# Moving the norm's apply step into the producing stage, chunk by chunk, and issuing each square one chunk ahead

## The chip, the cores and the metric

The kernel runs on the 8 cores of one Trainium2 chip. Each core takes one prompt of 2048 tokens and 16 of the 128 sample tokens, with all weights; the cores don't exchange data. The metric is the device time in microseconds of the slowest core for one launch.

## The reference, cut to what matters

Four layers, D = 1024 features. Even layers mix tokens by pooling, odd layers by a chunked gMLP; each is followed by a SwiGLU FFN. Before each of the two halves of a layer the stream `x` is normed and modulated:

```
for i in range(DEPTH):
    sh1, sc1, g1, sh2, sc2, g2 = _adaln(c, w_ada[i], b_ada[i])
    h = _rmsnorm(x, norm_mix[i]) * (1 + sc1) + sh1
    ...
    x = x + g1 * out
    h = _rmsnorm(x, norm_ffn[i]) * (1 + sc2) + sh2
    ff = (jax.nn.silu(h @ ffn_w_gate[i]) * (h @ ffn_w_up[i])) @ ffn_w_down[i]
    x = x + g2 * ff
return _rmsnorm(x, norm_final), ...
```

`_rmsnorm` divides by the root of the mean square over the 1024 features. The outputs are the normed stream, the last pooling rows and the normed v rows.

## The kernel before

**Layout.** `xT` holds the stream in fp32 with features on the partitions: 8 chunks `c` of 128 features by 2064 tokens. Tokens are in five blocks, four of 512 (0 to 3) and the 16 sample tokens (`SB`); every stage visits them in `ORDER` = SB, 0, 1, 2, 3 (line 419). `hT` is the normed, modulated input in bf16, `wk` the input of the next projection. PSUM has 8 banks of 512 fp32 columns; `alloc_bank` (line 301) hands them out in turn and passes over banks that are held.

**One engine queue per engine, in program order.** The program lists operations for TensorE, ScalarE, VectorE and the two DMA queues (weights on GpSimd's, the rest on SP's); each engine works its list strictly in order and waits by semaphore for what an operation reads or overwrites (`Plan`, line 46). So the order in which Python calls the helpers sets the order on every engine.

**The norm in two parts.** `norm_a` (line 543) is called for one chunk: ScalarE squares `xT[c]` into one of three `sq` buffers, TensorE multiplies it by a matrix of 1/1024 and adds the chunk into a held bank, so that after chunk 7 the mean square stands on all partitions. `norm_b` (line 563) does a whole block: Ln and Exp on ScalarE give `rstd` (`norm_rstd`, line 554, which also releases the bank), then for each of 8 chunks VectorE multiplies x, the modulation and rstd into one of three `tmp` buffers, and ScalarE adds the shift by an identity activation into `hT`. For the sample block three small VectorE operations and one ScalarE copy take their place. `final_b` (line 961) does the last norm and also transposes on TensorE, copies and sends the output.

**Stages.** Producers of `x` are the loading of the input (`xload_block`, line 506), the output projection of a mixer (`make_outproj`, line 602: per output chunk 8 matmuls of 512 columns) and the last third of the FFN's down projection (`make_down`, line 921: 6 matmuls per output chunk in the third group). After each output chunk the bank is added into `xT` by `x_update` on VectorE (line 590), and then the stage calls `co(oc)`, here `norm_a` of another block, chunk `oc`.

**The pipeline.** `pipeline` (line 395) runs steps; an item with offset `off` works at step `s` on block `ORDER[s-off]`. Before the change the items are, for a pool layer (line 1005), in this order within a step: `norm_b` of the first norm (offset 2), `norm_b` of the second (6), the producer left from the layer before (0) with `norm_a` of the first norm as its co-function (1), `zpool` (3), the output projection (4) with `norm_a` of the second (5). For a gMLP layer (lines 1010 and 1013): `norm_b` (2), the producer (0) with `norm_a` (1), `v_stage` (3); and later `norm_b` (2), output projection (0) with `norm_a` (1). At the end (line 1019): `final_b` (2), then the last down projection (0) with `norm_a` (1). When a pipeline runs dry, a co-function without a producer is run by itself for its 8 chunks. So in a step with all items `norm_b` of block k-2 is listed first, then the producer's chunks for block k, each followed by `norm_a` of block k-1.

**Other stages that the rows touch.** `zpool` (line 701) does four token tiles per block: `zA` (grouped matmuls, evicted half by ScalarE's copy and half by VectorE) and, a tile later, `zB` (band matrices, evicted by VectorE). `v_stage` (line 854) does gMLP's v projection, its layer norm and the spatial mixing. `gate_up` (line 896) is the FFN's first half; its weight tiles come through a ring of 8 slots, and a slot's next load waits for the slot's last reader.

Of the kernel before, what the change touches and what calls it, by code (L numbers as in the profile page):

```python
# [9 lines left out]
AF = mybir.ActivationFunctionType  # L10
ALU = mybir.AluOpType
# [158 lines left out]
def build_program(cfg):  # L170
# [224 lines left out]
    def pipeline(items, order, per_step=None):  # L395
        n = len(order)
        max_off = max(max(it[1], it[3] if len(it) > 2 else 0) for it in items)
        for step in range(n + max_off):
            if per_step is not None:
                per_step()  # L400
            for it in items:
                fn, off = it[0], it[1]
                jj = step - off
                has_fn = 0 <= jj < n
                if len(it) > 2:
                    co_fn, co_off = it[2], it[3]
                    jc = step - co_off
                    has_co = 0 <= jc < n
                    if has_fn and has_co:
                        fn(order[jj], (lambda c, bb=order[jc]: co_fn(bb, c)))  # L410
                    elif has_fn:
                        fn(order[jj], None)
                    elif has_co:
                        for c in range(8):
                            co_fn(order[jc], c)
                elif has_fn:
                    fn(order[jj])
# [88 lines left out]
    def xload_block(b, co=None):  # L506
        if b == SB:
            q = xl["n"] % 2
            xl["n"] += 1
            DMA("sync", stg[q][0:NS, :], xs[:, :], "xin%d" % q, w=bstg[q])  # L510
            bk = alloc_bank()
            for c in range(8):
                tr(ps[:, bk, c * 16:(c + 1) * 16], stg[q][0:NS, c * 128:(c + 1) * 128], ident[0:NS, 0:NS],
                   r=bstg[q] + [bCST], w=[PSB[bk]])
            VCOPY(xT[:, :, SEQ:SEQ + NS], ps[:, bk, 0:128].rearrange("p (c n) -> p c n", c=8),
                  r=[PSB[bk]], w=[X[c][SB] for c in range(8)])
            if co is not None:
                for c in range(8):
                    co(c)
            return  # L520
        for ti, tt in enumerate(range(4 * b, 4 * b + 4)):
# [20 lines left out]

    def norm_a(key, b, c):
        col0, n = blocks[b]
        if c == 0:
            bk = alloc_bank()
            nst[(key, b)] = bk
            held_banks.add(bk)
        bk = nst[(key, b)]
        q = nxt("sq", 3)  # L550
        ACT(sq[:, q, 0:n], xT[:, c, col0:col0 + n], AF.Square, r=[X[c][b]], w=[SQ[q]])
        mm(ps[:, bk, 0:n], ones_m[:, :], sq[:, q, 0:n], c == 0, c == 7, r=[SQ[q], bONES], w=[PSB[bk]])

# [9 lines left out]
    def norm_b(i, wh, pool_layer, b):  # L563
        par = i % 2
        ada_need(i, 3 * wh + 1)
        col0, n = blocks[b]
        rq = norm_rstd((i, wh), b)
        MSH = MODB[par][3 * wh]
        for c in range(8):
            tq = nxt("tq", 3)  # L570
            A = Amod[:, par, wh, c, :]
            sh = mod[:, par, (3 * wh) * 8 + c, :]
            if b != SB:
                STT(tmp[:, tq, 0:n], xT[:, c, col0:col0 + n], A[:, 0:1], rstd[:, rq, 0:n], ALU.mult, ALU.mult,
                    r=[X[c][b], AMOD[par][wh], RSTD[rq]], w=[TMP[tq]])
                ACT(hT[:, c, 16 + col0:16 + col0 + n], tmp[:, tq, 0:n], AF.Identity,
                    r=[TMP[tq], MSH], w=[H[c][b]], bias=sh[:, 0:1], scale=1.0)
                if pool_layer and wh == 0 and b == NPB - 1:
                    ACT(hlast[:, c, :], tmp[:, tq, n - 16:n], AF.Identity,
                        r=[TMP[tq], MSH], w=[bHLAST], bias=sh[:, 0:1], scale=1.0)  # L580
            else:
                TT(tmp[:, tq, 0:NS], xT[:, c, col0:col0 + NS], rstd[:, rq, 0:NS], ALU.mult,
                   r=[X[c][b], RSTD[rq]], w=[TMP[tq]])
                TT(tmp[:, tq, 0:NS], tmp[:, tq, 0:NS], A[:, 1:17], ALU.mult,
                   r=[TMP[tq], AMOD[par][wh]], w=[TMP[tq]])
                TT(hs32[:, c, :], tmp[:, tq, 0:NS], sh[:, 1:17], ALU.add,
                   r=[TMP[tq], MSH], w=[bHS32])
                ACOPY(hT[:, c, 16 + SEQ:16 + SEQ + NS], hs32[:, c, :], r=[bHS32], w=[H[c][b]])
# [13 lines left out]
    def make_outproj(i, W2d, src, SRC, m):  # L602
# [3 lines left out]
        def stage(b, co=None):  # L606
# [3 lines left out]
            col0, n = blocks[b]  # L610
            for oc in range(8):
# [280 lines left out]
    def make_ffn(i):  # L892
# [28 lines left out]
        def make_down(grp):  # L921
# [3 lines left out]
            def stage(b, co=None):  # L925
# [3 lines left out]
                col0, n = blocks[b]  # L929
                for oc in range(8):  # L930
# [61 lines left out]
    for i in range(DEPTH):  # L992
        pool_layer = (i % 2 == 0)
        n1a = (lambda b, c, i=i: norm_a((i, 0), b, c))
        n1b = (lambda b, i=i, pl=pool_layer: norm_b(i, 0, pl, b))
        n2a = (lambda b, c, i=i: norm_a((i, 1), b, c))
        n2b = (lambda b, i=i, pl=pool_layer: norm_b(i, 1, pl, b))
# [21 lines left out]
    pipeline([(final_b, 2), (prev_stage, 0, (lambda b, c: norm_a("fin", b, c)), 1)], ORDER)  # L1019
# [80 lines left out]
```

How the kernel before makes its waits and increments, by code:

```python
                def body(engine, e=e):  # L122
                    waited = {}
                    nwait = 0
                    for i, o in enumerate(self.ops[e]):
                        for t in o.deps:
                            if t[0] == "e":
                                name = "E_" + t[1]
                                val = cum[t[1]][t[2]]
                            else:
                                name = "D_" + t[1]
                                val = t[2] if t[2] is not None else self.dmacnt[t[1]]
                            if waited.get(name, 0) < val:
                                engine.wait_ge(sems[name], val)
                                waited[name] = val
                                nwait += 1
                        ins = o.fn(engine)
                        if o.dma is not None:
                            ins.then_inc(sems["D_" + o.dma], 16)
                        elif sig[e][i]:
                            ins.then_inc(sems["E_" + e], 1)
                    if e == "sync":
                        for sname in final_waits:
                            if sname in self.dmacnt:
                                engine.wait_ge(sems["D_" + sname], self.dmacnt[sname])
                    stats[e] = (len(self.ops[e]), nwait)
```

## Time and profile before

| what | value |
|---|---|
| median of 2 runs | 3155.39 us (3155.13 to 3155.65) |
| the profiled execution, device time | 3157.01 us |
| its span on the slowest core (6) | 3155.4 us; the other cores 3145.6 to 3154.0 |
| TensorE busy | 2696.8 us, 85% |
| VectorE busy | 1263.4 us, 40% |
| ScalarE busy | 745.4 us, 24% |
| mean granted TensorE clock, core 6 | 0.927 |

The profile is of one execution, on the slowest core; times in it are microseconds from the start of the span unless marked ns. PE is TensorE, DVE VectorE, ACT ScalarE, POOL GpSimd, SP SyncE; L346 is line 346 of the kernel. Many operations have the line of a helper (L346 every matmul, L357 every activation, L376 every scalar_tensor_tensor), so operations are told by their tiles, written out<-in. The device time of the profiled execution is 1.6 us above its span.

### The profile page before, as it was taken

The numbers are of one execution on the slowest core, as the hardware profiler recorded it, in microseconds if no ns is written. First come the engines' busy times: TensorE is split into PE (matmuls) and PEld (weight loads), VectorE is DVE, ScalarE is ACT, GpSimd is POOL, SyncE is SP. The second block draws the span as 40 slices with busy tenths as digits, with TensorE's granted clock in tenths as the row PEclk, the third lists the DMA queues.
The fourth block names the chain that finished last, engine by engine and source line by source line (L and its number), as shares of the span: only waits on it lengthen the run. The fifth ranks groups of instructions, "written<-read, shape, count | busy, mean of one in ns | idle before, by whom it ended". The sixth has DMA issues, their size and how long they took to land.

```text
span 3155.4 us, 47557 instructions; the slowest of 8 cores (3145.6 to 3155.4 us)
## 1 busy us (share of the span) xinstructions
PE 2696.8 (85%) x16698; PEld 1371.8 (43%) x16951; DVE 1263.4 (40%) x2764; ACT 745.4 (24%) x1396; POOL 227.0 (7%) x273
## 2 busy tenths in 40 slices
PE   1467999998778789999976799999867979999987
PEld 1343444444354344444434344444335424444443
DVE  1365232233574433324256523233457442323246
ACT  0444301101440331010144510111253052011122
POOL 2000000100001001010100010101000000000000
PEclk9678999999888899999988899999988989999986
DMA  9824434534105145444401343634312221232202
GB/s 159 147 35 85 54 54 61 81 45 70 21 1 68 14 54 81 54 61 65 69 6 17 48 62 47 85 57 61 54 21 28 28 27 28 28 54 28 34 24 85
DMA packets 247871, 165.54 MB, mean 52 GB/s; under 512 B 5267, under 2 KB 230987, under 8 KB 247610
## 3 DMA queue, kind: packets, MB, share of 16 engines
q0 software_dynamic: 238928, 137.77, 33.1%
q1 hardware_dynamic: 8714, 24.72, 2.4%
q8 instruction: 143, 2.34, 0.3%
q14 instruction: 86, 0.70, 0.1%
HBM read 291.39 MB, written 10.67 MB: 96 GB/s over the span
## 4 chain that ended last, share of the span: by engine, by line
PE 80%; ACT 7%; DVE 5%; issue 4%; DMA 3%; DVEq 0%; ACTq 0%; POOL 0%; SPq 0%; POOLq 0%
PE ps L346 78%; ACT hT L357 4%; PE ps L349 2%; DMA wsl<-w_ada 2%; DMA arena<-xp 1%; ACT rstd L357 1%; DVE tmp L376 1%; ACT sq L357 1%; DVE wk L376 1%; DVE tmp L366 1%; DVE small L786 0%; ACT small L357 0%; DVE small L784 0%; DVEq L134 0%; DVE hs L366 0%
## 5 line engine op out<-in xcount | busy, mean ns | idle before, releaser
L346 PE MATMUL ps<-hT,wsl 128*128 128x512 bf16 (+1 forms) x7533 | 1366.1, 337 | 9.1 <-issue 0.9
L346 PE MATMUL ps<-wk,wsl 128*128 128x512 bf16 (+1 forms) x4704 | 927.6, 347 | 37.7 <-ACT rstd L357 16.8
L346 PEld LDWEIGHTS ps<-hT,wsl 128*128 128x128 bf16 x7680 | 638.1, 98 | 720.3 <-issue 5.4
L366 DVE TENSOR_TENSOR wk<-ps,sq 128x512 bf16<-128x512 f32 (+1 forms) x440 | 253.6, 587 | 958.9 <-PE ps L346 947.8
L346 PEld LDWEIGHTS ps<-wk,wsl 128*128 128x128 bf16 x4800 | 407.0, 100 | 506.9 <-issue 93.7
L376 DVE SCALAR_TENSOR_TENSOR xT<-ps,mod,xT 128x512 f32<-128x512 f32 x512 | 383.1, 751 | 502.9 <-PE ps L346 500.2
L357 ACT ACTIVATE sq<-ps 128x512 bf16<-128x512 f32 (+1 forms) x440 | 225.1, 515 | 1485.2 <-PE ps L346 1482.8
L346 PE MATMUL ps<-sq,ones_m 128*128 128x512 bf16 (+1 forms) x350 | 134.2, 395 | 200.0 <-ACT sq L357 198.2
L357 ACT ACTIVATE sq<-xT 128x512 bf16<-128x512 f32 (+1 forms) x360 | 180.5, 540 | 364.4 <-PE ps L346 193.3
L346 PE MATMUL ps<-wsl,hT 128*128 128x256 bf16 (+1 forms) x1344 | 175.2, 291 | 30.5 <-DVE wk L376 15.1
L376 DVE SCALAR_TENSOR_TENSOR tmp<-xT,Amod,rstd 128x512 f32<-128x512 f32 x256 | 173.1, 746 | 48.3 <-ACT rstd L357 47.9
L357 ACT ACTIVATE hT<-tmp,mod 128x512 bf16<-128x512 f32 x256 | 172.0, 720 | 72.4 <-DVE tmp L376 71.7
L346 PEld LDWEIGHTS ps<-wsl,hT 128*128 128x128 bf16 (+1 forms) x1344 | 136.2, 104 | 57.6 <-issue 33.5
L346 PEld LDWEIGHTS ps<-sq,ones_m 128*128 128x128 bf16 x360 | 36.9, 103 | 272.4 <-issue 246.7
L331 POOL DMA_DIRECT2D wsl<-w_ada x96 | 84.7, 890 | 851.0 <-PE ps L346 849.6
L331 POOL DMA_DIRECT2D wsl<-ffn_w_gate x44 | 38.7, 880 | 949.7 <-PE ps L346 949.7
L349 PE MATMUL ps<-cstt,arena 128*128 128x128 f32 (+2 forms) x179 | 34.3, 353 | 63.5 <-DMA arena<-xp 33.8
L346 PE MATMUL ps<-scT,wsl 128*128 128x17 bf16 x1536 | 48.5, 172 | 35.7 <-DMA wsl<-w_ada 33.2
L366 DVE TENSOR_TENSOR wk<-ps,wk 128x512 bf16<-128x512 f32 (+1 forms) x80 | 46.0, 586 | 65.6 <-PE ps L346 65.6
L376 DVE SCALAR_TENSOR_TENSOR wk<-ps,colv,arena 128x128 bf16<-128x128 f32 x256 | 68.6, 342 | 0.0
L346 PEld LDWEIGHTS ps<-scT,wsl 128*128 128x128 bf16 x1536 | 47.0, 97 | 47.0 <-issue 36.9
L370 DVE TENSOR_SCALAR mod<-ps,colv 128x17 f32<-128x17 f32 x192 | 44.3, 233 | 48.7 <-PE ps L346 33.7
(74 smaller groups left out, 829.7 us busy)
## 6 DMA issues: line engine op xcount, KB each, us to landing
wsl<-w_ada POOLq DMA_DIRECT2D x96, 512.0 KB, 11.7
wsl<-ffn_w_gate POOLq DMA_DIRECT2D x44, 512.0 KB, 7.3
wsl<-ffn_w_up POOLq DMA_DIRECT2D x44, 512.0 KB, 8.4
wsl<-ffn_w_down POOLq DMA_DIRECT2D x44, 512.0 KB, 7.6
arena<-xp SPq DMA_DIRECT2D x16, 512.0 KB, 8.8
wsl<-gmlp_w_in POOLq DMA_DIRECT2D x16, 512.0 KB, 8.8
yp<-arena SPq DMA_DIRECT2D x16, 512.0 KB, 2.6
wsl<-pool_w_out POOLq DMA_DIRECT2D x8, 512.0 KB, 7.8
```

The lines of the kernel that those rows point to most:

```text
L331: P.op("gpsimd", lambda e: e.dma_start(out=dst, in_=src), w=[SLOT[s]], dma="w%d" % s)
L346: P.op("tensor", lambda e: e.matmul(out, lhsT, rhs, start=start, stop=stop), r=r, w=w)
L349: P.op("tensor", lambda e: e.transpose(out, in_, idn), r=r, w=w)
L357: P.op("scalar", lambda e: e.activation(out=out, in_=in_, func=func, **kw), r=r, w=w)
L366: P.op("vector", lambda e: e.tensor_tensor(out=out, in0=in0, in1=in1, op=op), r=r, w=w)
L370: P.op("vector", lambda e: e.tensor_scalar(out=out, in0=in0, scalar1=s1, scalar2=None, op0=op0), r=r, w=w)
L376: P.op("vector", lambda e: e.scalar_tensor_tensor(out=out, in0=in0, scalar=scalar, in1=in1, op0=op0, op1=op1), r=r, w=w)
```

## The change

`norm_a` and `norm_b` are both called per chunk now, with an opening call `c == -1`. `norm_a` at -1 takes and holds its bank and issues square 0; at chunk c it issues the matmul of c and then square c+1. `norm_b` at -1 calls `ada_need` and `norm_rstd` (Ln, Exp); at chunk c it issues that chunk's multiply and identity. A producer takes a list of co-functions with their offsets: it calls them all at -1 ahead of its first matmul, and then all of them after each output chunk, `norm_a` first. Per chunk the operations are the same as before.

```
 def pipeline(items, order, per_step=None):
...
-                    co_fn, co_off = it[2], it[3]
...
+                    act = [(cf, order[step - co]) for cf, co in it[2] if 0 <= step - co < n]
+
+                    def co(c, act=act):
+                        for cf, bb in act:
+                            cf(bb, c)
+                    if has_fn:
+                        fn(order[jj], co if act else None)
+                    elif act:
+                        for c in range(-1, 8):
+                            co(c)
...
 (in xload_block, make_outproj's and make_down's stage, ahead of the first matmul)
+            if co is not None:
+                co(-1)
...
+    def norm_sq(key, b, c):
+        col0, n = blocks[b]
+        q = nxt("sq", 3)
+        ACT(sq[:, q, 0:n], xT[:, c, col0:col0 + n], AF.Square, r=[X[c][b]], w=[SQ[q]])
+        nst[(key, b, "q", c)] = q
+
     def norm_a(key, b, c):
         col0, n = blocks[b]
-        if c == 0:
+        if c == -1:
             bk = alloc_bank()
             nst[(key, b)] = bk
             held_banks.add(bk)
+            norm_sq(key, b, 0)
+            return
         bk = nst[(key, b)]
-        q = nxt("sq", 3)
-        ACT(sq[:, q, 0:n], xT[:, c, col0:col0 + n], AF.Square, r=[X[c][b]], w=[SQ[q]])
+        q = nst.pop((key, b, "q", c))
         mm(ps[:, bk, 0:n], ones_m[:, :], sq[:, q, 0:n], c == 0, c == 7, r=[SQ[q], bONES], w=[PSB[bk]])
+        if c < 7:
+            norm_sq(key, b, c + 1)
...
-    def norm_b(i, wh, pool_layer, b):
+    def norm_b(i, wh, pool_layer, b, c):
         par = i % 2
-        ada_need(i, 3 * wh + 1)
         col0, n = blocks[b]
-        rq = norm_rstd((i, wh), b)
+        if c == -1:
+            ada_need(i, 3 * wh + 1)
+            nst[("rq", i, wh, b)] = norm_rstd((i, wh), b)
+            return
+        rq = nst[("rq", i, wh, b)]
...
-        for c in range(8):
...
-            pipeline([(n1b, 2), (n2b, 6), (prev_stage, 0, n1a, 1), (zpool, 3), (outp, 4, n2a, 5)],
+            pipeline([(prev_stage, 0, [(n1a, 1), (n1b, 2)]), (zpool, 3), (outp, 4, [(n2a, 5), (n2b, 6)])],
                      ORDER, per_step=step_pop)
...
-            pipeline([(n1b, 2), (prev_stage, 0, n1a, 1), (v_stage, 3)], ORDER, per_step=step_pop)
+            pipeline([(prev_stage, 0, [(n1a, 1), (n1b, 2)]), (v_stage, 3)], ORDER, per_step=step_pop)
...
-            pipeline([(n2b, 2), (outp, 0, n2a, 1)], ORDER, per_step=step_pop)
+            pipeline([(outp, 0, [(n2a, 1), (n2b, 2)])], ORDER, per_step=step_pop)
...
-    pipeline([(final_b, 2), (prev_stage, 0, (lambda b, c: norm_a("fin", b, c)), 1)], ORDER)
+    pipeline([(prev_stage, 0, [((lambda b, c: norm_a("fin", b, c)), 1)]), (final_b, 2)], ORDER)
```

The body of `norm_b`'s loop is unchanged. `final_b` stays a whole-block item and now comes after the producer within a step.

## Rows read from the trace of the kernel before

**Rows 1.** The page: its head, and TensorE's line of section 1.
```profile
span 3155.4 us, 47557 instructions; the slowest of 8 cores (3145.6 to 3155.4 us)
PE 2696.8 (85%) x16698; PEld 1371.8 (43%) x16951; DVE 1263.4 (40%) x2764; ACT 745.4 (24%) x1396; POOL 227.0 (7%) x273
```

**Rows 2.** Waits of TensorE: us in total, times, longest us.
```profile
PE ps L346 <- ACT sq L357: 198.2, 41, 13.0
PE ps L346 <- ACT rstd L357: 34.0, 20, 8.4
```

**Rows 3.** Timeline, layer 1's output projection: start, duration, engine, line, tiles, count [idle before].
```profile
1064.77 0.38 PE L346 MATMUL ps<-sq,ones_m 128*128 128x512 bf16 x1
1065.25 0.69 ACT L357 ACTIVATE rstd<-ps,epsc 128x512 f32<-128x512 f32 x1 [5.20 <-PE ps L346]
...
1066.76 5.39 DVE L376 SCALAR_TENSOR_TENSOR tmp<-xT,Amod,rstd 128x512 f32<-128x512 f32 x8 [0.97 <-ACT rstd L357]
1067.61 5.36 ACT L357 ACTIVATE hT<-tmp,mod 128x512 bf16<-128x512 f32 x8 [0.95 <-DVE tmp L376]
...
1072.87 2.18 ACT L357 ACTIVATE sq<-xT 128x512 bf16<-128x512 f32 x4
...
1073.74 0.59 PE L346 MATMUL ps<-sq,ones_m 128*128 128x512 bf16 x1 [5.77 <-ACT sq L357]
...
1074.12 3.60 PE L346 MATMUL ps<-wk,wsl 128*128 128x512 bf16 x8
...
1079.50 0.38 PE L346 MATMUL ps<-sq,ones_m 128*128 128x512 bf16 x1
...
1081.44 0.38 PE L346 MATMUL ps<-sq,ones_m 128*128 128x512 bf16 x1
...
1121.58 4.25 ACT L357 ACTIVATE sq<-xT 128x512 bf16<-128x512 f32 x8
```

**Rows 4.** Stretches (from:to, length, busy us, granted clock, DMA), TensorE.
```profile
1073.74:1077.50 3.76, 3.76 (x9) 0.50 0.00 0
925.00:948.00 23.00, 17.60 (x179) 1.00 0.01 2
```

**Rows 5.** Timeline, layer 1's first pipeline, a down projection of 6 matmuls per chunk.
```profile
798.86 0.38 PE L346 MATMUL ps<-sq,ones_m 128*128 128x512 bf16 x1
...
799.13 0.75 DVE L376 SCALAR_TENSOR_TENSOR xT<-ps,mod,xT 128x512 f32<-128x512 f32 x1 [1.04 <-PE ps L346]
...
800.37 0.38 PE L346 MATMUL ps<-sq,ones_m 128*128 128x512 bf16 x1
```

**Rows 6.** Stretches, TensorE: nine steps of down projections, in four stretches; first, and sum.
```profile
784.85:849.72 64.87, 42.77 (x167) 0.84 0.00 1
...
sum 192.63, PE 128.88; mean PE 32.22
```

**Rows 7.** Stretches, TensorE: eight steps of output projections, in four stretches; sum.
```profile
sum 192.28, PE 139.96; mean PE 34.99
```

**Rows 8.** Stretches, TensorE: the last step ahead of each FFN; sum of four.
```profile
sum 51.46, PE 16.36; mean PE 4.09
```

**Rows 9.** Stretches, TensorE: the mixers' first step without a producer; sum of four.
```profile
sum 65.57, PE 15.44; mean PE 3.86
```

**Rows 10.** Timeline of TensorE, `zpool` of block 2 in layer 2.
```profile
1711.36 1.21 PE L346 MATMUL ps<-pmat_sb,arena 128*128 128x128 bf16 x16 [6.26 <-ACT arena L360]
```

**Rows 11.** Stretches, TensorE: `zpool` of block 1; and the sum for blocks 2, 3.
```profile
1674.94:1681.64 6.70, 6.38 (x97) 1.00 0.01 2
...
sum 76.28, PE 40.18; mean PE 10.04
```

**Rows 12.** Timeline of TensorE: a transpose of the first loading, one of the final norm.
```profile
152.62 1.94 PE L349 MATMUL ps<-cstt,arena 128*128 128x128 f32 x8 [13.46 <-DMA arena<-xp]
...
3060.49 5.71 PE L349 MATMUL ps<-cstt,tmp 128*128 128x128 f32 x16 [2.17 <-DVE tmp L376]
```

**Rows 13.** The page, section 6: count, KB each, median us from issue to landing.
```profile
wsl<-ffn_w_up POOLq DMA_DIRECT2D x44, 512.0 KB, 8.4
```

More of the change, by code:

```diff
@@ L396, in pipeline @@
         n = len(order)
-        max_off = max(max(it[1], it[3] if len(it) > 2 else 0) for it in items)
+        max_off = 0
+        for it in items:
+            max_off = max(max_off, it[1])
+            if len(it) > 2:
+                for _, co_off in it[2]:
+                    max_off = max(max_off, co_off)
         for step in range(n + max_off):
@@ L405, in pipeline @@
                 if len(it) > 2:
-                    co_fn, co_off = it[2], it[3]
[L407 to L413, printed above, removed]
-                        for c in range(8):
-                            co_fn(order[jc], c)
+                    act = [(cf, order[step - co]) for cf, co in it[2] if 0 <= step - co < n]
[7 more added lines that the diff above has]
+                            co(c)
                 elif has_fn:
@@ L517, in xload_block @@
             if co is not None:
-                for c in range(8):
+                for c in range(-1, 8):
                     co(c)
             return
+        if co is not None:
+            co(-1)
         for ti, tt in enumerate(range(4 * b, 4 * b + 4)):
@@ L561, in norm_rstd @@
         return rq
-    def norm_b(i, wh, pool_layer, b):
+    def norm_b(i, wh, pool_layer, b, c):
         par = i % 2
-        ada_need(i, 3 * wh + 1)
         col0, n = blocks[b]
-        rq = norm_rstd((i, wh), b)
-        MSH = MODB[par][3 * wh]
[L569 to L588, printed above, removed]
@@ new lines, in norm_b @@
+        if c == -1:
[3 more added lines that the diff above has]
+        rq = nst[("rq", i, wh, b)]
+        if c == 7:
+            nst.pop(("rq", i, wh, b))
+        MSH = MODB[par][3 * wh]
+        tq = nxt("tq", 3)
+        A = Amod[:, par, wh, c, :]
+        sh = mod[:, par, (3 * wh) * 8 + c, :]
+        if b != SB:
+            STT(tmp[:, tq, 0:n], xT[:, c, col0:col0 + n], A[:, 0:1], rstd[:, rq, 0:n], ALU.mult, ALU.mult,
+                r=[X[c][b], AMOD[par][wh], RSTD[rq]], w=[TMP[tq]])
+            ACT(hT[:, c, 16 + col0:16 + col0 + n], tmp[:, tq, 0:n], AF.Identity,
+                r=[TMP[tq], MSH], w=[H[c][b]], bias=sh[:, 0:1], scale=1.0)
+            if pool_layer and wh == 0 and b == NPB - 1:
+                ACT(hlast[:, c, :], tmp[:, tq, n - 16:n], AF.Identity,
+                    r=[TMP[tq], MSH], w=[bHLAST], bias=sh[:, 0:1], scale=1.0)
+        else:
+            TT(tmp[:, tq, 0:NS], xT[:, c, col0:col0 + NS], rstd[:, rq, 0:NS], ALU.mult,
+               r=[X[c][b], RSTD[rq]], w=[TMP[tq]])
+            TT(tmp[:, tq, 0:NS], tmp[:, tq, 0:NS], A[:, 1:17], ALU.mult,
+               r=[TMP[tq], AMOD[par][wh]], w=[TMP[tq]])
+            TT(hs32[:, c, :], tmp[:, tq, 0:NS], sh[:, 1:17], ALU.add,
+               r=[TMP[tq], MSH], w=[bHS32])
+            ACOPY(hT[:, c, 16 + SEQ:16 + SEQ + NS], hs32[:, c, :], r=[bHS32], w=[H[c][b]])
@@ L610, in stage @@
             col0, n = blocks[b]
+            if co is not None:
+                co(-1)
             for oc in range(8):
@@ L929, in stage @@
                 col0, n = blocks[b]
+                if co is not None:
+                    co(-1)
                 for oc in range(8):
@@ L994, in build_program @@
         n1a = (lambda b, c, i=i: norm_a((i, 0), b, c))
-        n1b = (lambda b, i=i, pl=pool_layer: norm_b(i, 0, pl, b))
+        n1b = (lambda b, c, i=i, pl=pool_layer: norm_b(i, 0, pl, b, c))
         n2a = (lambda b, c, i=i: norm_a((i, 1), b, c))
-        n2b = (lambda b, i=i, pl=pool_layer: norm_b(i, 1, pl, b))
+        n2b = (lambda b, c, i=i, pl=pool_layer: norm_b(i, 1, pl, b, c))
         def step_pop(i=i):
```

## The prediction

> **What bounds the kernel now.** Read first the page's head with the engine totals [rows 1]: TensorE is busy 85% of 3155.4 us, so what other engines cost shows only where TensorE waits. Then the waits of TensorE [rows 2]: 198.2 us are spent before norm matmuls, in 41 waits for a square on ScalarE, and 34.0 us for a reading of the rstd bank. Then one step of a pipeline in order of time [rows 3], to see why that square is late. The last norm matmul of a step starts at 1064.77. ScalarE then does Ln and Exp (from 1065.25), VectorE eight multiplies (1066.76, 5.39 us), ScalarE eight identities (1067.61, 5.36 us), and only then, at 1072.87, the first square that the next norm matmul needs. TensorE has done one chunk meanwhile and stands 5.77 us before that matmul (1073.74). All of `norm_b` lies between a block and the squares of the next one, in the queues of two engines, and TensorE runs into it once per step. The stall also costs clock. The granted clock is 0.50 (1.2 GHz) for 3.8 us after it [rows 4], so the next eight matmuls last 3.60 us (1074.12), where later a whole chunk with its norm matmul takes 1.94 (1079.50 to 1081.44 [rows 3]). I therefore count whole steps, from the last norm matmul of one to that of the next: the stall, the slow stretch and the wait for the bank are then all in them.
>
> **The change part by part.** It adds and drops no arithmetic: the same squares, multiplies, identities and matmuls, no DMA, and every DMA queue keeps its order but SP's y outputs, which come one producer stage later with `final_b`. What moves is order: per chunk TensorE does the chunk and norm matmul c, ScalarE square c+1 and identity c, VectorE `x_update` c and multiply c.
>
> *Is one chunk long enough?* In a down stage with 6 matmuls per chunk the norm matmuls stand 1.51 us apart (798.86, 800.37 [rows 5]), in an output projection with 8 they stand 1.94 us apart [rows 3]. VectorE repeats its multiplies every 0.67 us (5.39/8) and ScalarE its identities every 0.67 (5.36/8) and its squares every 0.53 (4.25/8, at 1121.58 [rows 3]). So VectorE needs 1.34 us per chunk and ScalarE 1.20, both below TensorE. What counts is the chain. From the end of chunk c: `x_update` starts 0.27 later (798.86 to 799.13 [rows 5]), the multiply 0.67 after that, the identity 0.85 after the multiply began (1066.76 to 1067.61), the square c+2 behind it 0.62 later (1067.61+7*0.663=1072.25 to 1072.87), the matmul 0.76 to 0.87 after the square began (1072.87 to 1073.74): 3.2 us. Square c+2 is wanted two chunks after chunk c, that is at 3.9 us with 8 matmuls (no wait) and at 3.0 with 6 (a wait of 0.2). With a wait the chain closes over three chunks: (3.2+1.51)/3=1.57 us per chunk. A step lasts 8*1.57=12.6, say 12.7 us, with 6 matmuls and 8*1.945=15.6 with 8. The waits before chunk 0 for the bank go as well: the norm bank is taken before the chunks, and chunk 0 no longer gets the bank that Ln is reading.
>
> *Steps with a producer, 6 matmuls:* three before the mixers of layers 1, 2 and 3, nine in all, last 192.6 us together [rows 6]; 9*12.7=114.3. Layer 2 gives back 0.7, as the last multiply runs into `zpool`'s VectorE work. **77.6 us.** Bounds per step: 12.1 (no wait) to 13.6 (a chain 0.35 longer at each chunk), so 69 to 83.
>
> *Steps with a producer, 8 matmuls:* three each in layers 1 and 3, one each in 0 and 2, 192.3 us [rows 7]; 8*15.6=124.8. **67.5 us.** In the pool layers `n2b` of the sample block and of block 0 also moves into two output projections each, which have no stall now. There VectorE takes on 0.7 us per chunk, inside 1.94, and I cost it at nothing; a cover that fails at one chunk in two would cost 4*8*0.5*0.6, some 10 us.
>
> *Last step before the FFN:* no producer is left, and norm matmuls, squares and identities are all that runs. The four last 51.5 us [rows 8]. Now ScalarE does Ln and Exp (to 1.9 us), square 1, then identity and square in turn at 1.2 per chunk: square 7 starts at 3.5+5*1.2=9.5, the FFN begins at 10.4 instead of 12.9. **9.9 us**, between 0 (the same 16 instructions bind) and 12.
>
> *The same step ahead of the mixer,* where VectorE is still on older work, lasts 65.6 us in all [rows 9]. The squares again alternate with identities; **8 us**, 0 to 10.
>
> *`zpool` in layers 0 and 2.* Here `n1b` and `n2b` stand ahead of the pooling and its evictions wait behind them: 6.26 us at 1711.36, where the wait ends with ScalarE's copy [rows 10]. The four stretches last 76.3 us, a free one lasts 6.7 for four tiles [rows 11]; 8.8 with the last block's extra tile and output. For block 3 nothing stands ahead any more. For block 2 the identities of `n1b` stay ahead: first multiply 1.0 after the start, identity 0.85 later, eight of them 5.4 and their `hlast` copies some 1.1, then 1.0 for the copy and its hand-over, the 3.8 that are left of 6.7, and some 1.8 for the slow clock: 14.9. So 2*8.8+2*14.9=47.4. **29 us**, 21 to 37.
>
> *Final norm.* `final_b` comes after the producer stage, so Ln and Exp run beside it, and of the 2.17 us ahead of its transposes (3060.49 [rows 12]) some 1.1 stay for the last `x_update` and the first multiply. Five times about 0.9: **4.5 us**, 0 to 9. *First loading.* The step at 152.62 waits 13.46 us for xp [rows 12]; today block 1's norm runs in that wait, afterwards beside the loading that follows. A step before it loses a 5.8 us stall but then meets the same transfers. **2 us**, from 4 lost to 6 won, about the stall it could remove.
>
> *What is late next:* the FFN's first weights. The up tile is issued when chunk 3 of the last block has freed its slot; 4*1.94+10.4=18 us are left to the FFN, and it lands in 8.4 [rows 13].
>
> Sum: 77.6+67.5+9.9+8+29+4.5+2=198.5 us. The profiled execution took 3157.0 (span 3155.4 and 1.6 around it), so 2958.5; the median of the runs is 1.6 lower, and I give 2957. With all terms at their ends it would be 2931 to 3012; as they hardly fall together, my own range is 2938 to 2982.
>
> **The rivals.**
> *The chain is longer than counted, a short wait before every norm matmul.* With 4.8 us instead of 3.2, as when each hand-over between VectorE and ScalarE costs half an instruction more, the periods are 2.1 and 2.25: 9*8*0.53 + 12*8*0.3 = 67 us lost, 3024. For it: 6-matmul chunks have no reserve. Against: each hand-over was read from rows in which both engines run.
> *The clock sinks.* If those short waits brought 1.2 GHz, a matmul would take 3.60/8=0.45 us [rows 3], a chunk of seven 3.15 and a step 25: 9*(25-12.7)=111 lost, 3068. Against it: from 925 to 948 TensorE is busy 17.6 of 23 us and the granted clock is 1.00, 2.4 GHz [rows 4]; only the long stall shows 0.50. The Trainium skill, TensorE: Matmul & The Clock Gate, "A second HAM failure mode: psum-queue depth-cycling", speaks for it: there short idles between groups of 512-column matmuls made the clock swing. By that rule this case would have the larger chance; by the row it keeps a small one.
> *Transfers come late.* Were the FFN's weights or xp the next bound, four FFN starts at 10 us and 10 at the beginning would be lost: 3007. The 18 us against 8.4 speak against it, the wait of 13.46 for it.
> *Slower: square and identity lock step.* If each square in effect waited for the identity of the chunk just before it rather than two before, every chunk would carry the whole chain, 3.2+1.5=4.7 or 5.1 us: 9 steps of 37.6, 8 of 41 and 4 pool projections of 41 instead of some 15, with the other gains kept: 9*37.6+8*41-384.9+4*26=386 more, less 53, so 3488. Today a chunk costs 192.6/72=2.7 and 192.3/64=3.0 on average, so this decides once the chain of 3.2 passes 3*2.7-1.5=6.6 us. Against it: square c+1 is issued ahead of identity c, and `sq` and `tmp` have three buffers each.
>
> **How the numbers follow.** Forecast 0.80, longer chain 0.07, clock 0.04, transfers 0.04, lock step 0.05 (of which 0.02 lands near no change). The range for 8 in 10 is 2932 to 2996: my own with the near part of the longer chain and the late transfers. A measurement of this kernel tells about 2% (63 us) from no change; faster by more than that 0.95, within 0.02, slower 0.03.
>
> **What would show it.** TensorE's wait for squares falls from 198 to some 60 us, and those are in the steps without a producer; its wait for rstd falls below 15; norm matmuls stand 1.94 us apart from the first chunk to the last in the output projections and 1.55 to 1.65 in the down stages; the granted clock is 0.95 or more across these steps; `zpool` of block 3 takes under 9.5 us. The forecast is wrong if the 6-matmul steps take over 15 us, if the clock there stays near 0.84, or if TensorE waits for weights at the start of an FFN.

## The result and the profile after

The changed kernel takes 0.9492 of the time of the kernel before (95% interval 0.9476 to 0.9508). Its profiled execution took 2995.2 us (span 2993.7 on the slowest core, the others 2983.0 to 2990.8) where the one before took 3157.0: 161.8 us less. The forecast was 198.5 us less, 2957 us. The median of all runs is 2998.8 us, just beyond the range of 2932 to 2996, and the profiled execution lies just inside it; some executions were disturbed, and the ratios and spans here are of undisturbed ones. The direction of the change and the place of most of the gain are as forecast; 37 us of it are missing.

The page of the changed kernel, its head and TensorE's line [rows 1]:
```profile
span 2993.7 us, 47556 instructions; the slowest of 8 cores (2983.0 to 2993.7 us)
...
PE 2669.3 (89%) x16699; PEld 1365.8 (46%) x16951; DVE 1265.3 (42%) x2764; ACT 737.6 (25%) x1396; POOL 227.0 (8%) x273
```
TensorE's waits, total, times, longest [rows 2]:
```profile
PE ps L346 <- ACT sq L357: 95.0, 86, 6.4
...
PE ps L346 <- ACT rstd L357: 2.1, 2, 1.2
```
The wait for rstd is gone. The wait for squares has halved, but fell to 95 and not to some 60, and it now comes 86 times and not 41: many short waits have taken the place of a few long ones.

Stretches of TensorE in the changed kernel (from:to, length, busy, granted clock, DMA): a down step run with the sum of the nine [rows 6], output projections with the sum of the eight [rows 7], a last step before the FFN with the sum of four [rows 8], the first 5 us of layer 1's FFN, and last the sum for `zpool` of blocks 2 and 3 [rows 11]:
```profile
767.80:808.14 40.34, 37.22 (x167) 1.00 0.00 1
...
sum 120.17, PE 112.28; mean PE 28.07
...
996.54:1044.97 48.43, 46.54 (x213) 1.00 0.20 23
...
sum 130.55, PE 124.37; mean PE 31.09
...
1044.97:1057.72 12.75, 4.64 (x10) 0.69 0.65 80
...
sum 51.01, PE 17.40; mean PE 4.35
...
1057.72:1063.00 5.28, 5.05 (x28) 0.50 0.00 0
...
sum 48.67, PE 33.41; mean PE 8.35
```
By these sums the down steps gained 72.5 us of 77.6, the output projections 61.7 of 67.5, `zpool` 27.6 of 29, and the last steps before the FFNs 0.4 of 9.9. The granted clock in the interleaved steps is 1.00 (2.4 GHz), as forecast, in all these stretches but one: layer 2's last down step shows 0.90, as its first 3.1 us are at 0.58 after the pooling of the sample block, which TensorE was busy in for 7.2 of 10.2 us.

Where the steps lose is seen at the edge between two of them. Timeline of the changed kernel in layer 1's output projection (start, duration, engine, line, tiles, count, idle before), and two norm matmuls of the last step before the FFN:
```profile
1028.22 0.38 PE L346 MATMUL ps<-sq,ones_m 128*128 128x512 bf16 x1
...
1028.49 0.75 DVE L376 SCALAR_TENSOR_TENSOR xT<-ps,mod,xT 128x512 f32<-128x512 f32 x1 [0.53 <-PE ps L346]
1029.15 0.74 DVE L376 SCALAR_TENSOR_TENSOR tmp<-xT,Amod,rstd 128x512 f32<-128x512 f32 x1
1029.99 0.72 ACT L357 ACTIVATE hT<-tmp,mod 128x512 bf16<-128x512 f32 x1 [1.22 <-DVE tmp L376]
...
1030.62 0.61 ACT L357 ACTIVATE sq<-xT 128x512 bf16<-128x512 f32 x1
1031.14 0.67 ACT L357 ACTIVATE rstd<-ps,epsc 128x512 f32<-128x512 f32 x1
...
1031.38 0.38 PE L346 MATMUL ps<-sq,ones_m 128*128 128x512 bf16 x1 [1.05 <-ACT sq L357]
...
1032.43 0.61 ACT L357 ACTIVATE sq<-xT 128x512 bf16<-128x512 f32 x1
...
1048.23 0.38 PE L346 MATMUL ps<-sq,ones_m 128*128 128x512 bf16 x1 [2.89 <-ACT sq L357]
...
1053.95 0.58 PE L346 MATMUL ps<-sq,ones_m 128*128 128x512 bf16 x1 [0.55 <-ACT sq L357]
```
Read it as ScalarE's list of work. Chunk 7 ends at 1028.22; `x_update`, multiply 7 and identity 7 follow at 0.27, 0.93 and 1.77 us. Square 0 of the next block needs none of them (its x was finished a step earlier), but it was issued behind identity 7, so it starts at 2.40, and its matmul at 3.16. TensorE wanted it at 2.11 and waits 1.05. Ln and Exp come next and square 1 only behind them, at 1032.43. With 6 matmuls per chunk the first norm matmul is wanted earlier and the wait is 1.1 to 1.5.

### The profile page after: what moved, and what is told of

It is laid out like the page before. It is cut to its first block, busy times and chain, and to the rows that moved or that the text cites. A ratio compares the mean times of both kernels' runs of the same rounds, so it can differ in the third digit from the quotient of the medians.

```text
span 2993.7 us, 47556 instructions; the slowest of 8 cores (2983.0 to 2993.7 us)
## 1 busy us (share of the span) xinstructions
PE 2669.3 (89%) x16699; PEld 1365.8 (46%) x16951; DVE 1265.3 (42%) x2764; ACT 737.6 (25%) x1396; POOL 227.0 (8%) x273
## 4 chain that ended last, share of the span: by engine, by line
PE 82%; DVE 6%; issue 4%; DMA 4%; ACT 3%; DVEq 0%; ACTq 0%; POOL 0%; SPq 0%; POOLq 0%
PE ps L346 80%; DMA wsl<-w_ada 2%; PE ps L349 2%; DMA arena<-xp 2%; DVE tmp L376 1%; ACT sq L357 1%; DVE wk L376 1%; ACT hT L357 1%; DVE xT L376 1%; ACT rstd L357 1%; DVE small L808 0%; DVE small L806 0%; ACT small L357 0%; ACT arena L357 0%; DVEq L134 0%
## 5 line engine op out<-in xcount | busy, mean ns | idle before, releaser
L346 PEld LDWEIGHTS ps<-hT,wsl 128*128 128x128 bf16 x7680 | 639.7, 98 | 724.8 <-issue 13.5
L346 PE MATMUL ps<-wk,wsl 128*128 128x512 bf16 (+1 forms) x4704 | 895.2, 339 | 23.5 <-DVE xT L366 10.0
L346 PEld LDWEIGHTS ps<-wk,wsl 128*128 128x128 bf16 x4800 | 399.4, 98 | 460.4 <-issue 32.8
L357 ACT ACTIVATE sq<-xT 128x512 bf16<-128x512 f32 (+1 forms) x360 | 191.9, 538 | 280.3 <-DVE xT L366 163.3
L357 ACT ACTIVATE hT<-tmp,mod 128x512 bf16<-128x512 f32 x256 | 180.2, 717 | 118.6 <-DVE tmp L376 118.0
L376 DVE SCALAR_TENSOR_TENSOR tmp<-xT,Amod,rstd 128x512 f32<-128x512 f32 x256 | 184.2, 746 | 55.6 <-ACT rstd L357 45.6
```

Of the source, the lines that this page charges most:

```text
L346: P.op("tensor", lambda e: e.matmul(out, lhsT, rhs, start=start, stop=stop), r=r, w=w)
L357: P.op("scalar", lambda e: e.activation(out=out, in_=in_, func=func, **kw), r=r, w=w)
L376: P.op("vector", lambda e: e.scalar_tensor_tensor(out=out, in0=in0, scalar=scalar, in1=in1, op0=op0, op1=op1), r=r, w=w)
```

## The experiments

Each ratio is to the kernel before, measured beside it; a span is that of the profiled execution's slowest core.

**One part of the change alone.** First the interleaving without the early squares:
```
         if c == -1:
...
-            norm_sq(key, b, 0)
             return
...
+        norm_sq(key, b, c)
         q = nst.pop((key, b, "q", c))
         mm(...)
-        if c < 7:
-            norm_sq(key, b, c + 1)
```


> The changed kernel, but each square is issued after its output chunk and not one chunk ahead. Theory (a norm matmul needs 3.2 us after the end of the chunk before it: x_update 0.27+0.67, multiply, identity, square behind that identity, hand-over): then matmul c+1 starts at the end of chunk c plus 3.2, and with the 1.68 us (6 matmuls) or 2.10 us (8) of a chunk the period is half of their sum: 2.44 and 2.65 us per chunk, steps of 19.5 and 21.2 us, where the changed kernel has about 13.4 and 16.3 and the kernel before 21.4 and 24.0. 9*6.1+8*4.9=94 us over the changed kernel's 2994: about 3088, 0.979 of the kernel before. Rival of the prediction (lock step, every chunk carries the chain and the chunk): 4.7 and 5.1 us per chunk, steps of 38 and 41, over 3300. Rival (the interleaving alone is what pays, the order of the squares is indifferent): 2994 to 3005.

Measured: 0.9868 (0.9853 to 0.9884), span 3112.2. Norm matmuls in layer 1's output projection:
```profile
1064.82 0.38 PE L346 MATMUL ps<-sq,ones_m 128*128 128x512 bf16 x1 [1.16 <-ACT sq L357]
...
1066.75 0.38 PE L346 MATMUL ps<-sq,ones_m 128*128 128x512 bf16 x1
...
1069.91 0.38 PE L346 MATMUL ps<-sq,ones_m 128*128 128x512 bf16 x1 [1.05 <-ACT sq L357]
...
1071.85 0.38 PE L346 MATMUL ps<-sq,ones_m 128*128 128x512 bf16 x1
```
The stretch around them (length, busy, granted clock):
```profile
1063.00:1098.72 35.72, 26.94 (x118) 1.00 0.21 26
```
The matmuls go in pairs, 1.93 and 3.16 us apart: one chunk at TensorE's own pace, then one that waits out the whole chain. That is a loop over two chunks of 5.1 us, 2.55 per chunk, as the theory has it (2.65), and 3.16 is the chain that the prediction gave as 3.2. So the chain was read rightly, and the lock step of one whole chain in every chunk does not arise. The span is 24 us above the 3088 expected; 13 to 19 of these lie in the first loading, where the first output projection starts at a median of 185.4 us over the cores, against 166 and 172 in two executions of the changed kernel.

Then the early squares without the interleaving, the kernel before with:
```
             held_banks.add(bk)
+            norm_sq(key, b, 0)
         bk = nst[(key, b)]
-        q = nxt("sq", 3)
-        ACT(sq[:, q, 0:n], xT[:, c, col0:col0 + n], AF.Square, r=[X[c][b]], w=[SQ[q]])
+        q = nst.pop((key, b, "q", c))
         mm(...)
+        if c < 7:
+            norm_sq(key, b, c + 1)
```

> The kernel before, with only the squares issued one chunk ahead inside a step; the apply step stays whole, ahead of the producer. Theory: the first square still stands behind all eight identities, so the stall of some 6 us per step stays and nothing else was late: 3145 to 3160, TensorE's wait for squares stays near 198 us. Rival (the early squares are what pays, by keeping TensorE fed after the stall): below 3100.

Measured: 0.9994 (0.9984 to 1.0004). TensorE's waits:
```profile
PE ps L346 <- ACT sq L357: 188.9, 33, 12.4
...
PE ps L346 <- ACT rstd L357: 34.0, 20, 8.4
```
By themselves the early squares are worth nothing; on top of the interleaving they are worth 3112 - 2994 = 118 us, of which 13 to 19 lie in the first loading.

**The edge of a step.** Square 0 of the next block is issued over the edge:
```
-            norm_sq(key, b, 0)
+            if (key, b, "q", 0) not in nst:
+                norm_sq(key, b, 0)
             return
...
         if c < 7:
             norm_sq(key, b, c + 1)
+        elif b != ORDER[-1]:
+            norm_sq(key, ORDER[ORDER.index(b) + 1], 0)
```


> The changed kernel, with square 0 of the next block issued right after the last norm matmul of a block, ahead of the last identity. Theory (at a step's edge ScalarE's order is what TensorE waits for: last identity, square 0, Ln, Exp, square 1): the wait of 1.05 to 1.49 us ahead of the first norm matmul goes in the 12 steps that have it, but square 1 still stands behind that identity, Ln and Exp, so TensorE waits 0.4 (8 matmuls) to 1.3 us (6 matmuls) at the second norm matmul instead; a step gains one square, 0.5 to 0.66 us, the drains the same: 8 to 12 us less than the changed kernel, span 2982 to 2986, ratio near 0.946. Rival (the chain is longer in every chunk, the edge is only where it shows first): no gain, 2992 to 2996. Rival (the first wait is the whole of it): 12 waits of 1.2 and four of 2.9 go, 24 us, span 2970.

Measured: 0.9456 (0.9441 to 0.9471), span 2980.7. The last two down steps of layer 1 last 13.41 and 13.88 us (before this edit 13.97 and 14.41), the last output projection step 16.11 (16.75). That is the gain of one square, as expected, and the wait has moved to the second norm matmul of the step: 0.86 and 1.14 us in these down steps, 0.41 in the output projection.

Now two squares ahead, over the edge and inside the step:
```
-            norm_sq(key, b, 0)
+            for c0 in (0, 1):
+                if (key, b, "q", c0) not in nst:
+                    norm_sq(key, b, c0)
             return
...
-        if c < 7:
-            norm_sq(key, b, c + 1)
+        if c < 6:
+            norm_sq(key, b, c + 2)
+        elif b != ORDER[-1]:
+            norm_sq(key, ORDER[ORDER.index(b) + 1], c - 6)
```


> The changed kernel with the squares issued two chunks ahead, over the edge of a step too: squares 0 and 1 of the next block stand ahead of the last two identities. Theory: then neither the first nor the second norm matmul waits, square 2 stands behind Ln and Exp and is not yet wanted: steps of 12.1 to 12.6 us with 6 matmuls and 15.5 to 15.7 with 8, where the changed kernel has up to 14.4 and 16.75; 12 steps by 1.2 to 1.8 us are 18 us, and the four steps ahead of an FFN gain two squares, 1.1 us each: some 22 us less than the changed kernel, span 2968 to 2976, ratio near 0.942; TensorE's wait for squares falls from 95 to some 70 us. Rival (longer chain in every chunk): steps stay at 13.4 and 16.3, span 2990 to 2996.

Measured: 0.9378 (0.9365 to 0.9392), span 2959.0, waits for squares 62.5 us. Its stretches, nine down steps, eight output projections, four last steps before an FFN:
```profile
756.51:792.73 36.22, 36.22 (x169) 1.00 0.00 1
...
sum 110.96, PE 110.96; mean PE 27.74
...
sum 123.93, PE 123.93; mean PE 30.98
...
1025.00:1036.11 11.11, 4.29 (x11) 0.65 0.71 93
...
sum 44.41, PE 16.70; mean PE 4.18
```
and the same edge as above in its timeline:
```profile
1011.41 0.38 PE L346 MATMUL ps<-sq,ones_m 128*128 128x512 bf16 x1
...
1011.87 0.67 ACT L357 ACTIVATE rstd<-ps,epsc 128x512 f32<-128x512 f32 x1
1012.63 0.63 ACT L357 ACTIVATE rstd<-rstd 128x512 f32<-128x512 f32 x1
1013.16 0.61 ACT L357 ACTIVATE sq<-xT 128x512 bf16<-128x512 f32 x1
1013.35 0.38 PE L346 MATMUL ps<-sq,ones_m 128*128 128x512 bf16 x1
```
Norm matmuls follow at 1.94 us straight over the edge: in the 17 steps TensorE's busy time equals the length. The sums, 111.0 and 123.9, are at or below those forecast for the change itself (114.3 and 124.8), and the last steps are at 44.4 (41.6 forecast, 51.0 with the change). The time is the forecast's too, in part by luck: the steps with a producer are 4.2 us under their forecast, the last steps 2.8 over theirs. It is lower than I expected of this run by 9 to 17 us: part of that is the loading (first output projection at a median of 165.8 us, see below), and v's part (`v_stage`) in layers 1 and 3 is 5 us shorter in all.

This run changes two things, and two more take them apart: over the edge only (squares 0 and 1 early, then one ahead), and inside only (two ahead, none over the edge).

```
 edge only:
-            norm_sq(key, b, 0)
+            if (key, b, "q", 0) not in nst:
+                norm_sq(key, b, 0)
             return
...
         if c < 7:
-            norm_sq(key, b, c + 1)
+            if (key, b, "q", c + 1) not in nst:
+                norm_sq(key, b, c + 1)
+        elif b != ORDER[-1]:
+            norm_sq(key, ORDER[ORDER.index(b) + 1], 0)
+            norm_sq(key, ORDER[ORDER.index(b) + 1], 1)
 inside only:
             norm_sq(key, b, 0)
+            norm_sq(key, b, 1)
             return
...
-        if c < 7:
-            norm_sq(key, b, c + 1)
+        if c < 6:
+            norm_sq(key, b, c + 2)
```


> The changed kernel with squares 0 and 1 of the next block issued over the edge, ahead of the last identity, but one chunk ahead inside a step, as it is. Theory (over the edge the first two squares are early; inside, square 2 again stands behind identity 0, and that behind Ln, Exp and the first multiply): third norm matmul waits some 1.5 us with 6 matmuls, 0.2 with 8: steps of 13.4 to 13.7 and 15.7 us, the steps ahead of an FFN one identity longer than with two ahead, 11.3 from norm matmul to norm matmul; span 2968 to 2976. Rival (the edge is all): steps of 12.1 and 15.5 as with two ahead throughout, span 2955 to 2961.

> The changed kernel with squares two chunks ahead inside a step, but none over its edge: squares 0 and 1 stand behind the last identity. Theory: the first norm matmul keeps its wait of 1.05 to 1.5 us, the rest run free: steps of 13.5 to 13.7 us with 6 matmuls and 16.5 to 16.7 with 8, the steps ahead of an FFN 11.8 to 12.2; span 2978 to 2986. Rival (the distance inside a step is all): steps of 12.1 and 15.5, span 2955 to 2961.

Measured: 0.9445 (0.9423 to 0.9466), span 2980.1, and 0.9439 (0.9410 to 0.9468), span 2971.2. The spans lie 4 us above and 7 us below what I expected; the steps themselves are near the two expectations, and off by most with the edge only, where one lasts 14.03 us (13.7 at most expected) and the one before the FFN 11.87 (11.3). Waiting norm matmuls in the down steps of layer 1, with the edge only:
```profile
781.85 0.38 PE L346 MATMUL ps<-sq,ones_m 128*128 128x512 bf16 x1 [1.02 <-ACT sq L357]
795.88 0.38 PE L346 MATMUL ps<-sq,ones_m 128*128 128x512 bf16 x1 [1.51 <-ACT sq L357]
```
and with the inside only:
```profile
773.39 0.38 PE L346 MATMUL ps<-sq,ones_m 128*128 128x512 bf16 x1 [1.19 <-ACT sq L357]
787.12 0.38 PE L346 MATMUL ps<-sq,ones_m 128*128 128x512 bf16 x1 [1.49 <-ACT sq L357]
```
The lines look alike, but the first two are the third norm matmul of their steps and the others the first. In us, by steps in layer 1 (the last column is the last step before the FFN, here from norm matmul to norm matmul):
```
                     down steps       output projection steps   before FFN
the change (again)   13.96  14.40     16.32  16.76              12.37
edge only            13.41  14.03     15.54  15.90              11.87
inside only          13.44  13.73     16.33  16.75              11.77
both                 12.09  12.23     15.54  15.54              10.73
```
With 8 matmuls the edge is nearly all. With 6 either half alone saves 0.4 to 0.7 us, and both together 1.9 and 2.2. With the edge only, square 2 stands behind identity 7, Ln, Exp and identity 0; with the inside only, square 0 stands behind identity 7. Each is wanted by then.

**The last step before an FFN.** In a step without a producer, all squares and norm matmuls first:
```
                     elif act:
-                        for c in range(-1, 8):
-                            co(c)
+                        for cf, bb in act:
+                            for c in range(-1, 8):
+                                cf(bb, c)
```


> The changed kernel, but in a step without a producer all squares and norm matmuls are issued first and the apply step after them. Theory (the drain ahead of an FFN is set by ScalarE's list: two Ln and Exp pairs, 8 squares, 16 identities, and behind them the FFN's first silu): the last step before an FFN falls from 12.75 to about 7.2 us, but TensorE soon stands in the FFN's first weight tile, as banks come free only after the silu behind all identities: that tile's stretch grows by 4 to 5.5 us. Net 0 to 2 us per layer, span 2984 to 2996, ratio 0.946 to 0.950. Rival (the alternation of squares and identities in the drain is a plain loss): four times 5.5 us and the slow clock behind it, some 25 us, span 2966 to 2972.

Measured: 0.9446 (0.9433 to 0.9459), span 2977.2. The last step before the FFN falls to 7.2 us, but TensorE then stands in the FFN's first weight tile, here in layer 1's timeline of TensorE:
```profile
1058.34 20.43 PE L346 MATMUL ps<-hT,wsl 128*128 128x512 bf16 x96 [5.08 <-ACT sq L357]
```
ScalarE in the same stretch:
```profile
1051.35 5.36 ACT L357 ACTIVATE hT<-tmp,mod 128x512 bf16<-128x512 f32 x8 [1.02 <-DVE tmp L376]
1056.72 1.28 ACT L357 ACT_TABLE_LOAD   x1
1058.02 1.65 ACT L357 ACTIVATE sq<-ps 128x16 bf16<-128x16 f32 x4
```
Eight identities, a load of the activation table, and only then the FFN's first silu, which frees the banks. In layer 1 the drain (the step in which the pipeline runs dry) and the first tile together last 7.17 + 36.72 = 43.9 us, with the change 12.75 + 31.06 = 43.8. So here the theory holds: ScalarE's list, not TensorE, sets the end. The 16 us that the run won all the same (12 against the changed kernel's second execution, below) I had not expected. Half of them lie in the gMLP layers, ahead of the mixer, where no silu stands behind the identities: from the last norm matmul beside the producer to the end of v's part it takes 103.7 and 103.9 us, with the change 107.5 and 108.2. Three more are the load's by the medians over the cores, and each pool layer gives some 2.4 between its first output projection and its FFN's first down projection, which I did not follow further.

Next the drain goes under the FFN, on top of two squares ahead. In `gate_up`, where `drain` holds the two steps' co-functions, `todo` gives out one chunk of the first or two of the second:
```
+                if ti == 0 and drain:
...
+                    seq = [(fc, b) for bs in (ORDER[0:3], ORDER[3:4], ORDER[4:5]) for fc in range(2) for b in bs]
...
+                        if todo and b != SB:
+                            todo.pop(0)()
                         bu = alloc_bank()
```
While it runs, silu writes to a part of `arena` and not to `sq`.

> Squares two chunks ahead as in the run before, and the two steps without a producer ahead of each FFN are issued between the matmuls of the FFN's first weight tile, which takes its blocks in another order (sample, 0, 1 for both columns, then 2, then 3). Theory (these drains cost TensorE 10.7 us each, and the 1.4 to 2.7 us of slow clock behind them): without the drain the FFN's first tiles land late by some 4.5 us and block 3 waits some 2 us, so 4 to 6 us per layer are won, span 2930 to 2945. Rival (the transfers fill all that the drain took): 2955 to 2962. Rival (transfers in time): 43 us and the clock, 2905 to 2915.

Measured: 0.942 (0.9405 to 0.9435), span 2969.5: 10 us worse than without this edit, beyond all three expectations. TensorE's waits in layer 1's first tile:
```profile
1051.15 6.05 PE L347 MATMUL ps<-hT,wsl 128*128 128x512 bf16 x27 [2.60 <-ACT hT L358]
1060.61 2.57 PE L347 MATMUL ps<-hT,wsl 128*128 128x512 bf16 x4 [3.41 <-ACT hT L358]
```
It waits for identities, not for weights: no wait for a weight tile stands among its waits there. But ScalarE is not full: from 1055 to 1073.28 us it is busy 8.94 of 18.28 us. Two lists hold each other up:
```profile
1058.30 0.69 DVE L367 TENSOR_TENSOR wk<-ps,sq 128x512 bf16<-128x512 f32 x1 [3.05 <-ACT sq L358]
1058.91 2.73 DVE L377 SCALAR_TENSOR_TENSOR tmp<-xT,Amod,rstd 128x512 f32<-128x512 f32 x4
1059.74 2.71 ACT L358 ACTIVATE hT<-tmp,mod 128x512 bf16<-128x512 f32 x4 [1.55 <-DVE tmp L377]
```
VectorE's multiplies stand behind an FFN product that waits for a silu of ScalarE's, and ScalarE's identities wait for these multiplies. Two loads of the activation table, 1.28 us each, stand in ScalarE's list there too. With TensorE's waits the granted clock was 0.72 from 1055 to 1073 us. Putting the mixers' drains under `zpool` and `v_stage` as well did pay:

```
+            if co is not None:
+                co(-1)
...
                 vq = vA(tt)
+                if co is not None:
+                    co(2 * (tt % 4))
+                    co(2 * (tt % 4) + 1)
```
(`zpool` the same, behind `zA`.)

> As the run before, and the mixers' steps without a producer are issued between the token tiles of zpool or v_stage, two chunks a tile. Theory (first of these steps costs 14 to 15.6 us in the changed kernel, of which 8 norm matmuls are 2 to 3): some 6 to 10 us per layer more, span 2900 to 2920. Rival (zpool's and v_stage's evictions on ScalarE then wait behind squares and identities and TensorE waits for them): no more than 2 us per layer, 2925 to 2945.

Measured: 0.9377 (0.9362 to 0.9392), span 2956.0, 13.5 us below the run before: 3.4 per layer, more than the rival has and less than the theory, and from a start that was worse than expected.

**The first loading and the final norm.**

In `pipeline`, ahead of a load:
```
+                        if fn is xload_block and len(act) == 2:
+                            for c in range(-1, 8):
+                                act[1][0](act[1][1], c)
+                            act = act[0:1]
...
```
then the changed kernel once more, and with the final norm moved back:
```
-    pipeline([(prev_stage, 0, [((lambda b, c: norm_a("fin", b, c)), 1)]), (final_b, 2)], ORDER)
+    pipeline([(final_b, 2), (prev_stage, 0, [((lambda b, c: norm_a("fin", b, c)), 1)])], ORDER)
```


> The changed kernel, but while the input is loaded (layer 0's first five steps) the apply step stands whole ahead of the load, as before the change. Theory (interleaving there puts squares and identities between ScalarE's evictions of the loaded tiles, and the next tile's transfer waits for them): the first output projection starts 4 to 6 us earlier, at a median over the cores of 166 to 168 us where the changed kernel has 172.0 and the kernel before 166.5; span 2986 to 2991. Rival (the later start is jitter of the transfers from run to run): the median stays at 170 to 174, span 2991 to 2996.

> The changed kernel itself once more, as a second profiled execution beside the others. Theory (the later first output projection belongs to the change): its median over the cores is 169 to 174 us again, span 2988 to 2996. Rival (jitter of the transfers): it falls anywhere between 162 and 174.

> The changed kernel with the final norm's whole-block step ahead of the down projection again, as before the change. Theory (Ln, Exp and the first multiply then stand between two producer stages): the last part, from the start of the last third of the down projection to the end, grows by 5 to 7 us, span 2995 to 3001, ratio 0.949 to 0.951. Rival (the transposes wait for VectorE in either order): no change, 2988 to 2996.

With the whole step in the load the first output projection starts at a median of 162.8 us over the cores, span 2982.3, ratio 0.9461 (0.9448 to 0.9475). But the changed kernel again, in its second profiled execution, starts it at 166.2 (160.4 to 170.5 over the cores), where its first had 172.0 (164.2 to 176.3) and the kernel before 166.5 (162.3 to 170.5); its span is 2988.9, its ratio 0.9471 (0.9424 to 0.9518). So 6 us lie between two executions of one kernel, which I put down to the transfers, and my theory of a cost of 4 to 6 us in the load falls as stated: 3 us may be left, which is inside the spread. The final norm ahead of the producer: 0.9532 (0.9478 to 0.9586), and the last part, from the start of the last down projection to the end, lasts 126.6 us as a median over the cores, against 126.9 before and 120.1 with the change. That term is 6.8 us, and the order alone makes 6.5 of it.

**The best version.** The edits of two squares ahead and of the load together, and then with the mixers' drains under their stages; both diffs stand above.

> Two edits together: squares two chunks ahead over the edge, and the apply step whole while the input is loaded. Theory (two separate causes, the second mostly met by the first already, as the first output projection starts at a median of 165.8 us there and at 162.8 with the whole step): 2 to 4 us below the 2959 of the squares alone, span 2952 to 2958. Rival (separate and additive): 11 us, 2946 to 2950.

Measured: 0.9356 (0.9317 to 0.9395), span 2949.0; the first output projection starts at a median of 161.0 us. The span is in the rival's range, 10 us below the two squares alone, but the two ranges lie closer together than the load's spread of 6 us, so that the run does not decide between them.

> As the run before, and the mixers' steps without a producer are issued between the token tiles of zpool or v_stage; the drains ahead of the FFNs stay as they are. Theory (this hosting gave 13 us on top of the hosted FFN drains, which themselves cost some 10): 2940 to 2946, ratio near 0.933. Rival (the gain belonged to the state that the hosted FFN drains left): no better than 2952.

Measured: 0.9317 (0.9290 to 0.9344), the fastest of all. Its page:
```profile
span 2943.0 us, 47826 instructions; the slowest of 8 cores (2933.1 to 2943.0 us)
...
PE 2670.7 (91%) x16951; PEld 1361.1 (46%) x16951; DVE 1258.6 (43%) x2764; ACT 740.9 (25%) x1396; POOL 226.6 (8%) x273
```

## Why the prediction fell short, point by point

**The chain inside a step: right.** 3.2 us forecast, 3.16 read, and the pairs of the run with the interleaving alone show it as the price when a square stands behind its own chunk's identity. Inside the steps, past the first two or three norm matmuls, they stand 1.94 and 1.51 to 1.65 us apart, as forecast.

**The step that failed: "square c+2 is wanted two chunks after chunk c".** That holds from chunk to chunk, not over the edge of a step. Square 0 of a block is issued at the opening call, behind identity 7 of the block before, so it is wanted one chunk after chunk 7; and square 1 stands behind Ln and Exp as well, 1.3 us of ScalarE's time that the prediction's loop did not hold. In the 6- and 8-matmul steps this cost 5.9 and 5.8 us (120.2 against 114.3, 130.6 against 124.8). With two squares ahead over the edge both sums fall to the forecast or below it.

**The last step before the FFN: the term that was most off.** It was forecast at 10.4 us each, with Ln and Exp done at 1.9 and square 1 behind them; they are 12.75. The alternation at 1.13 us per chunk is as forecast (1.2), but it starts later, for the same reason: identity 7, square 0, Ln and Exp come one after the other, and the first norm matmul waits 2.89 us. Two squares ahead make it 11.1. The bound of 0 given beside the 9.9 is what came.

**What was not in the sum.** The FFN's first weight tiles begin at a low clock for longer, a term that the prediction left out without a reason: the granted clock is 0.50 (1.2 GHz) until 1063 us, 5.3 us into layer 1's FFN, where before the change it was back at 1.00 from 1129, 2.7 us after the FFN's start at 1126.3. In the step ahead of it TensorE did one norm matmul per 1.13 us. The first weight tile in layers 0 to 2 and the first group of tiles in layer 3 are together 6.1 us longer (207.1 against 201.0). On core 6 the first output projection starts 6.3 us later, where 2 won were forecast; by the repeated execution that is mostly the transfers' spread between executions.

**The account.** On core 6, 5.2 us in the down steps, 5.8 in the output projections, 9.4 in the last steps before the FFNs, 6.1 in the first tiles, 8.3 in the load: 34.8 of the 36.7 us that are missing. The other terms nearly cancel: `zpool` of blocks 2 and 3 is 1.4 short and its other blocks are slower, the mixers' first steps gave some 10 for 8, the final norm 6.8 for 4.5.

**The rivals.** A longer chain in every chunk: no, the distances inside the steps and the runs at the edge speak against it. Late transfers: at the FFNs no, as the changed kernel's waits name no FFN weight, and even with the drains put under the first tile TensorE waited for identities; at the first loading 8.3 us are missing on this core, within the spread between executions. Lock step: no, not even without the early squares, where a loop over two chunks forms. The clock: the steps' short waits did not make it sink. In the run with the interleaving alone TensorE waits some 1.05 us at every second chunk, is busy 26.94 of 35.72 us, and the granted clock is 1.00. The rule of the Trainium skill, TensorE: Matmul & The Clock Gate, "A second HAM failure mode: psum-queue depth-cycling", by which frequent short idles between groups of such matmuls make the clock swing, would have put these stretches at a mix of both levels; the trace of that run does not agree.

**Open.** Why the clock stays low longer into the FFN was only read from rows. Whether the load costs 3 us or nothing is inside the spread. The best version's gain over the two squares alone, 16 us by the spans, is measured for both of its edits together with that spread in it. Why the last step before the FFN, 11.1 us with two squares ahead, stays 0.7 above its forecast of 10.4 was not looked into.

## What to carry to other kernels

When two pipelined loops share in-order queues, write out the queue of the engine between them across the edge of a step, not only for the steady state: work that is ready a whole step early still waits if it is listed behind the last dependent operation of the step before. Issue such work far enough ahead that the once-per-step operations (here Ln and Exp) fit in as well; one chunk paid 118 us, and a second one 30 to 35 more by the two executions of the changed kernel. Before a drain is shortened on one engine, see which list the next stage's first dependent operation stands in: here the silu stood at the end of ScalarE's. And work put between the matmuls of the next stage can tie two in-order lists together, as the drain did under the FFN.

## What the runs showed of the hardware that I had not expected

The granted clock held at 1.00 with waits of 1.05 us at every second chunk, but in the drains, with one 128x512 norm matmul per 1.13 us, it fell to 0.50. ScalarE loads an activation table, 1.28 us, between the norm's functions and the FFN's silu, and in the drain that stood in TensorE's way. The first output projection, which follows the first loading, starts up to 12 us apart on the cores of one execution, and its median start differs by 6 us between two executions of the same kernel.
